# First layer: q and k of the first head pair projected from x times the norm's vector, with the root applied to the products; squares on GpSimd

## The diff under test

In layer 0, rows of x are multiplied by the norm's vector alone (VectorE rows 0 to 2, ScalarE rows 3 to 7; all eight on VectorE for the first chunk) into `hs`, and q and k of the first pair are projected from that. The reciprocal root is also written to SBUF (`tA`, `tB`), and VectorE multiplies the products by it in PSUM ahead of their eviction. Then `scale_rows` writes the full norm over the same rows of `hs`, for v and everything later; TensorE projects v of the first pair and k of the second one chunk behind. For the last chunk the full norm is written in attention's steps 1 to 4, and its v and second k are projected in attention. GpSimd takes the squares of chunks 1 to 3. Two weight tiles are loaded ahead of x, two more after its first chunk, the one-hot rows and the rest between and behind the squares; most of the small vectors (`pv`) come after x, whose pieces are now contiguous in HBM. PSUM bank 6 is free to attention's fillers from step 1 on and bank 7 from step 5.

```diff
@@ -74,7 +74,7 @@
             w0.append(("v", nxt, 2))
-            w1 = [("v", nxt, 3)] + ks[:3] + us[1]
+            w1 = [("v", 0, 3)] * ((l, m) == (0, 0)) + [("v", nxt, 3)] + ks[:3] + us[1]
             w2 = ks[3:] + [("q", nxt, 2), ("q", nxt, 0), ("gA", nxt, 2), ("q", nxt, 1)] + us[2]
@@ -125,7 +125,7 @@
     waiting = []
-    empty = {6: 0, 7: 0}
+    empty = {6: 1, 7: 5} if l == 0 else {6: 0, 7: 0}
     held = {}
@@ -471,18 +471,27 @@
+            refill(2)
             g.dma_start(out=cb[:, :], in_=cb_d).then_inc(cb_in, lands(cb_in, "cb"))
             pool.wait_ge("x", 0, 3)
-            refill(4)
-            pool.wait_ge("x", 3, 3)
-            refill(RING - 4)
+            refill(2)
             g.dma_start(out=kz[64:72, :, :, :], in_=oh_d).then_inc(oh_in, lands(oh_in, "oh", 0))
+            for c in range(1, NCH):
+                for j in range(4):
+                    if c >= 2:
+                        pool.wait_ge("stat", 0, c - 2)
+                    pool.wait_ge("x", c, j)
+                    g.tensor_tensor(sq[:, c % 2, 2 * j:2 * j + 2, :], xs[:, c, 2 * j:2 * j + 2, :],
+                                    xs[:, c, 2 * j:2 * j + 2, :], ALU.mult).then_inc(pool.sem, pool.mark("sq", 0, c, j))
+                if c == 2:
+                    refill(1)
+            refill(RING - 5)
             g.dma_start(out=wpl[:, :, :, :], in_=w_pool_d).then_inc(wpl_in, lands(wpl_in, "wpl"))
...
                     g.dma_start(out=kz[64:72, :, :, :], in_=oh_d).then_inc(oh_in, lands(oh_in, "oh", l))
-                done = {(l, "q", 0), (l, "k", 0), (l, "v", 0)}
+                done = {(l, "q", 0), (l, "k", 0)} if l == 0 else {(l, "q", 0), (l, "k", 0), (l, "v", 0)}
                 for item in [("start",)] + orders[l]:
@@ -503,11 +512,12 @@
             s = sp.e
-            s.dma_start(out=pv[:, :], in_=pvec_d).then_inc(pv_in, lands(pv_in, "pv"))
+            s.dma_start(out=pv[:, 0:PV_CW0], in_=pvec_d[:, 0:PV_CW0]).then_inc(pv0_in, lands(pv0_in, "pv first"))
             for c in range(NCH):
                 for j in range(4):
-                    s.dma_start(out=xs[:, c, 2 * j:2 * j + 2, :], in_=x_d[c, :, 2 * j:2 * j + 2, :]).then_inc(
+                    s.dma_start(out=xs[:, c, 2 * j:2 * j + 2, :], in_=x_d[c, j]).then_inc(
                         x_in[c][j], lands(x_in[c][j], "x", c, j))
+            s.dma_start(out=pv[:, PV_CW0:], in_=pvec_d[:, PV_CW0:]).then_inc(pv_in, lands(pv_in, "pv"))
             for l in range(L):
@@ -595,12 +605,40 @@
+            def first_projections():
+
+                for c in range(NCH):
+                    bq = FIRST_BANKS["q", c]
+                    wq, wk = weights(0, "q", 0), weights(0, "k", 0)
+                    claim(bq, "q", 0, 0, c)
+                    claim(bq + 1, "k", 0, 0, c)
+                    for kc in range(8):
+                        pe.wait_ge("xg", c, kc)
+                        ins = t.matmul(bank(bq), wq[:, kc, :], hs[:, c, kc, :], start=(kc == 0), stop=(kc == 7))
+                        if kc == 7:
+                            ins.then_inc(pe.sem, pe.mark("Pq", 0, 0, c))
+                        ins = t.matmul(bank(bq + 1), wk[:, kc, :], hs[:, c, kc, :], start=(kc == 0), stop=(kc == 7))
+                        if kc == 7:
+                            ins.then_inc(pe.sem, pe.mark("Pk", 0, 0, c))
+                    if c == 3:
+                        used(0, "q", 0)
+                        used(0, "k", 0)
+                    stat(0, c)
+                    if c > 0:
+                        bv = FIRST_BANKS["v", c - 1]
+                        w = weights(0, "v", 0)
+                        claim(bv, "v", 0, 0, c - 1)
+                        project_v(w, 0, c - 1, bv, 0, 4).then_inc(pe.sem, pe.mark("Pv", 0, 0, c - 1))
+                        w = weights(0, "k", 1)
+                        claim(bv + 1, "k", 0, 1, c - 1, also=("k other", 0, 1, c - 1))
+                        project(w, 0, c - 1, bv + 1).then_inc(pe.sem, pe.mark("Pk", 0, 1, c - 1))
+
             def mixer(l):
...
                 use = 0
-                for c in range(NCH):
-                    if l == 0 and c < 3:
-                        stat(n, c + 1)
+                if l == 0:
+                    first_projections()
+                for c in range(NCH if l > 0 else 0):
                     for kind in ("q", "k", "v"):
@@ -610,15 +648,8 @@
                             used(l, kind, 0)
-                    if l > 0 and c == 0:
+                    if c == 0:
                         stat(n, 3)
-                    if l == 0 and c == 2:
-                        w = weights(l, "k", 1)
-                        for c1 in range(3):
-                            claim(use % 6, "k", l, 1, c1, also=("k other", l, 1, c1))
-                            project(w, n, c1, use % 6).then_inc(pe.sem, pe.mark("Pk", l, 1, c1))
-                            use += 1
-                        use -= 3
                 for item in orders[l]:
@@ -819,11 +849,16 @@
                 b = 6 + c % 2
-                act.wait_ge("pv")
+                act.wait_ge("pv first")
                 act.wait_ge("stat", n, c)
...
                 act.wait_ge("log", n, c)
+                if n == 0:
+                    if c >= 2:
+                        act.wait_ge("k scaled", c - 2)
+                    a.activation((tA, tB)[c % 2][:, :], bank(b), AF.Exp, scale=-0.5).then_inc(
+                        act.sem, act.mark("rstd copy", c))
                 a.activation(bank(b), bank(b), AF.Exp, scale=-0.5).then_inc(act.sem, act.mark("rstd", n, c))
@@ -834,32 +869,56 @@
-            def first_squares(c):
+            def first_rows(c, *rows):
+                for kc in rows:
+                    act.wait_ge("x", c, kc // 2)
+                    a.activation(hs[:, c, kc, :], xs[:, c, kc, :], AF.Copy,
+                                 scale=pv[:, GCOL[0] + kc:GCOL[0] + kc + 1]).then_inc(act.sem, act.mark("xg", c, kc))
+
+            def second_keys(c):
+                act.wait_ge("Pk", 0, 1, c)
+                b = FIRST_BANKS["v", c] + 1
+                for h in range(2):
+                    a.activation(kz[0:64, 1, h, chunk(c)], bank(b)[h * 64:(h + 1) * 64, :], AF.Copy).then_inc(
+                        act.sem, act.mark("k other", 0, 1, c))
+
+            def first_evictions():
+
+                act.wait_ge("pv first")
+                a.activation(early[:, :], pv[:, PV_EPS:PV_EPS + 1], AF.Square)
                 for j in range(4):
-                    if c >= 2:
-                        act.wait_ge("stat", 0, c - 2)
-                    act.wait_ge("x", c, j)
-                    a.activation(sq[:, c % 2, 2 * j:2 * j + 2, :], xs[:, c, 2 * j:2 * j + 2, :], AF.Square).then_inc(
-                        act.sem, act.mark("sq", 0, c, j))
+                    act.wait_ge("x", 0, j)
+                    a.activation(sq[:, 0, 2 * j:2 * j + 2, :], xs[:, 0, 2 * j:2 * j + 2, :], AF.Square).then_inc(
+                        act.sem, act.mark("sq", 0, 0, j))
+                for c in range(NCH):
+                    root(0, c)
+                    b = FIRST_BANKS["q", c]
+                    if c < 3:
+                        first_rows(c + 1, 3, 4, 5)
+                    act.wait_ge("q scaled", c)
+                    for h in range(2):
+                        a.activation(qz[0:64, h, chunk(c)], bank(b)[h * 64:(h + 1) * 64, :], AF.Copy).then_inc(
+                            act.sem, act.mark("q" if h else "q half", 0, 0, c))
+                    if c < 3:
+                        first_rows(c + 1, 6, 7)
+                    act.wait_ge("k scaled", c)
+                    for h in range(2):
+                        a.activation(kz[0:64, 0, h, chunk(c)], bank(b + 1)[h * 64:(h + 1) * 64, :], AF.Copy).then_inc(
+                            act.sem, act.mark("k other", 0, 0, c))
+                    if c > 0:
+                        second_keys(c - 1)
...
                 n = MIX[l]
-                for c in range(NCH):
-                    if l == 0 and c < 3:
-                        first_squares(c + 1)
-                        root(0, c + 1)
+                if l == 0:
+                    first_evictions()
+                for c in range(NCH if l > 0 else 0):
                     act.wait_ge("Pq", l, 0, c)
...
                                      AF.Copy).then_inc(act.sem, act.mark("q" if h else "q half", l, 0, c))
-                    if l == 0 and c == 2:
-                        for c1 in range(3):
-                            act.wait_ge("Pk", l, 1, c1)
-                            for h in range(2):
-                                a.activation(kz[0:64, 1, h, chunk(c1)], bank(3 + c1)[h * 64:(h + 1) * 64, :],
-                                             AF.Copy).then_inc(act.sem, act.mark("k other", l, 1, c1))
-                    if l > 0 and c == 0:
+                    if c == 0:
                         root(n, 3)
@@ -953,7 +1010,7 @@
             def scale_rows(n, c, lo=0, hi=8):
```

(60 more changed lines are left out.)

## The computation

```python
def rms_norm(x, g):
    xf = x.astype(jnp.float32)
    y = xf * lax.rsqrt(jnp.mean(xf * xf, axis=-1, keepdims=True) + RMS_EPS)
    return (y * g.astype(jnp.float32)).astype(x.dtype)

for layer in range(DEPTH):
    h = rms_norm(x, norm_mix_g[layer])
    proj = h @ w_in[layer]                                     # (B,S,IN_WIDTH)
    q, k, v, u, gates = jnp.split(proj, splits, axis=-1)
    y_a = moba_attention(q.reshape(hs), k.reshape(hs), v.reshape(hs)) @ w_branch_a[layer]
    y_b = multiscale_pool(u, w_pool[layer], pool_scale[layer]) @ w_branch_b[layer]
    g = sigmoid(gates).reshape(B, S, 2, D_MODEL)
    x = x + (g[:, :, 0] * y_a + g[:, :, 1] * y_b) @ w_out[layer]
    h = rms_norm(x, norm_ffn_g[layer])
    x = x + conv_gated_mlp(h, w_up[layer], conv_w[layer], conv_b[layer], w_down[layer])
return rms_norm(x, norm_final_g)
```

## The kernel as it stood

| | us |
|---|---|
| times, three runs | 1840.38, 1889.41, 1925.73 (median 1889.41) |
| time of the profiled execution | 1840.38 |
| spans of its cores | 1836.3 to 1839.1 |
| span of the page's core | 1838.2 |
| PE busy | 1802.0 (98%) |
| DVE busy | 1130.9 (62%) |
| ACT busy | 842.5 (46%) |
| POOL busy | 448.5 (24%) |

### Profiler output for the unedited kernel

The page is one execution under the profiler, slowest core; times in us unless marked ns, Lnnn a source line. Parts: engine busy times, 40 slices in busy tenths (PEclk is TensorE's granted clock), DMA queues, the critical chain, the costliest instruction groups (busy, mean ns, idle before and its releaser), DMA issues.

```text
span 1838.2 us, 30347 instructions; the slowest of 8 cores (1836.3 to 1839.1 us)
## 1 busy us (share of the span) xinstructions
PE 1802.0 (98%) x11128; PEld 885.7 (48%) x11128; DVE 1130.9 (62%) x1627; ACT 842.5 (46%) x1008; POOL 448.5 (24%) x442
## 2 busy tenths in 40 slices
PE   5999999999999999999999999999999999999997
PEld 2666544444444444444466665444444444444443
DVE  5755743336777377567785657333477755765777
ACT  5688862224543044044448888322345412422444
POOL 1000000006433034034630000000354412421445
PEclk9999999999999999999999999999999999999999
DMA  8421212221422222322042221222222222222224
GB/s 218 65 33 27 44 30 35 35 35 18 70 35 41 40 35 31 50 37 35 11 71 32 35 32 31 35 35 35 35 47 38 44 41 32 41 38 41 33 31 183
DMA packets 59904, 84.39 MB, mean 46 GB/s; under 512 B 25568, under 2 KB 29792, under 8 KB 59744
## 3 DMA queue, kind: packets, MB, share of 16 engines
q0 software_dynamic: 33760, 60.40, 21.8%
q1 hardware_dynamic: 26000, 22.06, 4.2%
HBM read 129.44 MB, written 8.39 MB: 75 GB/s over the span
## 4 chain that ended last, share of the span: by engine, by line
PE 93%; DVE 2%; DMA 2%; issue 1%; SPq 1%; ACT 1%; POOL 0%; DVEq 0%; POOLq 0%; ACTq 0%
PE ps L587 52%; PE ps L771 15%; PE ps L642 6%; PE ps L756 6%; PE ps L661 4%; PE ps L727 3%; PE ps L734 3%; PE ps L594 3%; DMA xs<-xt 2%; SPq L509 1%; DVE hs L966 1%; DVE tv L1202 1%; DVE yst L966 0%; PE ps L706 0%; PE ps L577 0%
## 5 line engine op out<-in xcount | busy, mean ns | idle before, releaser
L587 PE MATMUL ps<-hs,ring 128*128 128x512 bf16 x4608 | 1049.6, 380 | 2.2 <-DVE gm L1104 1.6
L587 PEld LDWEIGHTS ps<-hs,ring 128*128 128x128 bf16 x4608 | 447.7, 98 | 535.3 <-issue 8.9
L873 ACT ACTIVATE Pt<-ps 128x1024 bf16<-128x1024 f32 (+1 forms) x320 | 279.3, 895 | 64.9 <-PE ps L642 57.6
L771 PE MATMUL ps<-hid,ring 128*128 128x512 bf16 x1408 | 305.9, 379 | 0.0
L1202 DVE SCALAR_TENSOR_TENSOR tg<-ps,pv,tg 128x1024 f32<-128x1024 f32 (+2 forms) x176 | 225.8, 1283 | 91.9 <-ACT tg L931 82.3
L443 POOL TENSOR_TENSOR hid<-tg,tv 128x1024 bf16<-128x1024 f32 x82 | 193.1, 2354 | 356.5 <-DVE tv L1202 347.8
L1202 DVE SCALAR_TENSOR_TENSOR tv<-ps,pv,tv 128x1024 f32<-128x1024 f32 (+2 forms) x176 | 225.8, 1283 | 69.8 <-ACT tv L931 60.2
L931 ACT ACTIVATE tg<-ps,pv 128x1024 f32<-128x1024 f32 x88 | 106.0, 1204 | 320.4 <-PE ps L587 320.4
L771 PEld LDWEIGHTS ps<-hid,ring 128*128 128x128 bf16 x1408 | 137.4, 98 | 166.5 <-issue 2.0
L931 ACT ACTIVATE tv<-ps,pv 128x1024 f32<-128x1024 f32 x88 | 106.0, 1205 | 183.9 <-PE ps L587 183.9
L642 PE MATMUL ps<-qz,kz 72*128 72x512 bf16 (+3 forms) x640 | 169.9, 346 | 0.4 <-ACT Pt L873 0.4
(11 more groups left out here) (84 smaller groups left out, 1255.6 us busy)
## 6 DMA issues: line engine op xcount, KB each, us to landing
ring<-w_up POOLq DMA_DIRECT2D x88, 256.0 KB, 4.1
ring<-w_in POOLq DMA_DIRECT2D x64, 256.0 KB, 4.9
xs<-xt SPq DMA_DIRECT2D x16, 512.0 KB, 18.1
yt<-yst SPq DMA_DIRECT2D x16, 512.0 KB, 2.7
ring<-w_down POOLq DMA_DIRECT2D x32, 224.0 KB, 4.1
ring<-w_ab POOLq DMA_DIRECT2D x16, 256.0 KB, 4.0
ring<-w_out POOLq DMA_DIRECT2D x16, 256.0 KB, 4.9
ring<-w_down POOLq DMA_DIRECT2D x16, 256.0 KB, 4.4
```

Source lines behind the costliest of these rows:

```text
L587: ins = t.matmul(bank(b), w[:, kc, :], hs[:, c, kc, :], start=(kc == 0), stop=(kc == 7))
L771: ins = t.matmul(bank(b), w[:, kc, :], hid[:, kc, chunk(c)], start=(kc == 0), stop=(kc == hi - lo - 1))
L873: a.activation(Pt[:, pi, 0:w], ps[:, sl * 1024:sl * 1024 + w], AF.Exp, scale=0.125).then_inc(act.sem, act.mark("E", l, s))
```

## A guess before measuring

GpSimd's squares were to bound the stage ahead of attention; 8.7 us gained there, less 1.95 for v and about 1 for a PSUM bank, left some 6: 1840.4 - 6 = 1834.4 us, range 1827 to 1902.

## Measured

The kernel now needs 0.77% more time.

The changed kernel is slower. It takes 1855.32 us in the median, and its time over that of the kernel before is 1.0077 (95% interval 1.0059 to 1.0095), some 14 us. The profiled execution took 1854.3 us against 1840.38. The ratios, not the medians, leave out executions in which one die ran at a lower clock. The forecast was 6 us less.

What follows compares the result with a forecast made beforehand.

Steps and rivals of the forecast that it cites:

- VectorE's loop stays near 11 us a chunk: Ahead of attention, VectorE's loop, with three raw rows and two products of 0.69 us, stays near 11 us a chunk.
- GpSimd is the new limit, its squares ending near 47 us: Ahead of attention, GpSimd's 12 squares at 2.35 us (28.2 us) start about 18.5, end near 47 and set the limit.
- first exponential at 53.5 us: At attention's start, root (1.9 us), product of q (0.7) and six ScalarE copies (3.6) follow the squares; 8.7 us earlier.
- 3 us lost in attention: In layer 0's attention, later v costs TensorE 1.95 us, a PSUM bank without filler in five steps about 1 us.
- The strongest way to the other side: Ahead of attention, GpSimd's squares beside VectorE's traffic take 3.5 us (42 in all); attention starts at 66, time 1846 us.

## Review

### Why the prediction was wrong

**The sign was wrong, and the main cause is a stall that the sum did not have.** The forecast was 6 us faster; the kernel became 14 us slower (1854.3 against 1840.38 in the profiled executions, ratio 1.0077 with interval 1.0059 to 1.0095). About 10 us is VectorE standing still beside GpSimd; the rest of the miss of 20 us is attention, 9.2 us longer instead of 3, and a first stage that even without the stall is ready 3.7 us later than the sum had it (first exponential at 57.2 instead of 53.5). VectorE's multiply of a 128x512 f32 row in SBUF by a column takes 0.48 us alone; while GpSimd's squares of x follow on one another it hardly gets through, and two rows took 8.1 us each, the time of four squares. Two stretches of three rows took 10.5 us each on the slowest core. The root's products of q and k stand behind them in VectorE's order, TensorE waited 10.9 us for the rows, and the first scores came at 66.9 us instead of 61.6. With nine of these rows on ScalarE and nothing else altered, the kernel took 1844.06 us (ratio to the kernel before 1.0024) and its cores, formerly 9.6 us apart, lay within 2.0. With the rows left on VectorE and the squares cut to 16 of 512 columns, none of the rows took over 0.56 us and the one execution took 1840.79.

The Trainium skill says in "SBUF — State Buffer", section "Who interferes with whom", that VectorE's two-port modes and GpSimd exclude each other for whole instructions, and that a VectorE instruction with at most one SBUF input outside those modes does not contend. The trace agrees on the second: eight rows of the full norm, root in PSUM, took 5.34 us with squares beside them, and 5.36 in the kernel before without. If the raw row runs in such a mode, which no run shows, it would by the first wait for one square, 1.9 us; it waited through four, although by the recorded starts it had begun 0.33 us ahead of them (19.69 against 20.02), and the measurement decides.

**Step: "VectorE's loop stays near 11 us a chunk".** This is the step that failed first. From one chunk's root times q to the next VectorE took 17.5 us, then 9.4 and 8.3, and ahead of the first it had already stood still for some 9 us. I had priced three rows by their length alone; the last chunk's, with GpSimd done, did take 1.26 us.

**Step: GpSimd is the new limit, its squares ending near 47 us.** The role was wrong, and the time (47.0) was right by luck. They cost 1.93 us each, not the 2.35 of the product in the gated MLP that I sized them by, 5 us less in all; a start 1.5 us later, 3.6 us of waiting for x and 0.6 for a DMA's issue made up for it. No engine's idle time in the trace ends with them.

**Step: first exponential at 53.5 us.** It was 69.4. Without the stall (rows on ScalarE) it is 57.2 on the slowest core and up to 59.6 on others. There the squares are done at 44.7 us, but ScalarE takes up the last root only at 51.2: the root, eight rows and six copies keep it busy without a pause from 30.4 us on, 10.4 us a chunk, so the path went through ScalarE and not through the squares. Even the repaired stage reaches its first scores only 5 us before the old one (56.6 against 61.6 on the latest cores).

**Step: 3 us lost in attention (1.95 for v, 1 for a closed PSUM bank).** The term was mis-sized: attention of layer 0 takes 192.1 us instead of 182.9 in the mean of the cores, 9.2 more, and much the same whether a core stood still long or not (191.7 to 192.7). With the last chunk's norm and v back ahead of attention, PSUM bank 7 open from the start with them and nothing else altered, it took 182.5 to 184.9, but began 7 us later on the slowest core (73.3), and the kernel took 1853.5 us. Where it goes is seen on core 1 of the kernel before, where attention starts at 59.4 us, in stretches of 5 us (length, then busy time and count of TensorE, its weight loads, VectorE, ScalarE, GpSimd; granted clock; DMA share, GB/s):

```profile
55.00:60.00 5.00, 5.00 (x49) 3.25 (x47) 2.66 (x4) 1.21 (x4) 1.06 (x2) 1.00 0.39 57
60.00:65.00 5.00, 4.36 (x68) 3.52 (x67) 4.53 (x16) 3.92 (x6) 0.53 (x1) 1.00 0.67 103
65.00:70.00 5.00, 5.00 (x90) 4.19 (x88) 2.21 (x7) 4.02 (x5) 0.00 (x0) 1.00 0.05 12
```

and on core 1 of the kernel with the rows on ScalarE, where it starts at 54.7:

```profile
55.00:60.00 5.00, 2.08 (x17) 0.81 (x15) 3.29 (x7) 4.33 (x8) 0.00 (x0) 0.74 0.63 103
60.00:65.00 5.00, 2.98 (x26) 2.69 (x26) 5.00 (x11) 0.85 (x2) 0.00 (x0) 0.50 0.00 0
65.00:70.00 5.00, 5.00 (x60) 3.92 (x59) 3.25 (x11) 2.75 (x3) 0.00 (x0) 0.73 0.05 10
```

In these stretches TensorE idles 4.9 us instead of 0.6, since ScalarE still copies k when attention starts (2.9 us) and VectorE's mask of the block scores stands behind rows of norm (2.0). Behind that idle time the granted clock is 0.50, the lower of its two levels (1.2 instead of 2.4 GHz); some 6.8 us of work done there (busy time by the share of each stretch at the low level) cost 3.4 us more than at full clock. With 1.95 us for v that is 4.3 + 3.4 + 1.95 = 9.65, and attention is 9.6 us longer on this core (192.5 against 182.9). The split between waits and clock is an estimate from such rows; no run separated them, but two more cores bear it out. In the changed kernel on its slowest core (4.8 us more idle, 5.6 us of work at the lower clock) the sum gives 9.6 us and 9.6 were measured; with the rows on ScalarE on the slowest core (4.1 and 10.8 us) it gives 11.5, and attention is 11.4 us longer there than in the mean before (194.3 against 182.9). No run shows the 1 us that the sum had for the bank. Moving the rows four steps later only exchanged waits (attention 192.6 us in the mean of the cores, against 192.1), and moving two ScalarE copies behind the second exponential as well brought it to 191.3.

**The strongest way to the other side** had the right meeting and the wrong loser: GpSimd's squares were to be slowed by VectorE to 3.5 us, for 1846 us. They took 1.89 us in the median and 2.1 at most, and VectorE paid. That 1855 us still lies within the range is no merit of the sum: its upper side was the spread of the kernel before.

**What stays open:** with the rows on ScalarE and the last chunk's norm and v back ahead of attention the kernel is still 4 to 5 us slower than before (ratio 1.0028, 1.0017 to 1.0039). Its first scores come at 62.9 to 64.2 us against 58.9 to 61.6, which accounts for 2.6 us on the latest cores; ScalarE's 10.4 us a chunk are the likely reason, and no run took them apart. On three cores, the slowest among them, attention is also 1.6 us longer (184.5 us), and the clock is the likely cause. The slowest core's TensorE did only 0.95 us of work between 55 and 60 us, ahead of the scores at 64.0, and the granted clock was 0.50 from 60 to 65 us and 0.56 from 65 to 70. On a core where attention takes 182.9 us, the clock is 0.57 and then 1.00 in these stretches; within attention 5.0 us of work ran at the lower clock on the slowest core and 1.2 on that one, which by half the difference is 1.9 us. Later start (2.4 us on the slowest core) and longer attention (1.6) come to 4.0 us, and its span is 3.6 us over that of the slowest core before (1842.7 against 1839.1).

### What to carry to other kernels

Before moving work to GpSimd, list what VectorE does in the same microseconds, and look at each operation's form and not only its length: a short fast multiply from SBUF to SBUF (0.48 us alone) stood still through four and five GpSimd instructions here, while a longer one that reads PSUM (0.74 us) passed. When a stage is brought forward, check that every engine at its end is free too: a start 8.6 us earlier was worth nothing, as the queues of ScalarE and VectorE, and TensorE's clock after its idle time, took it back. An engine group whose mean is three times its median is the first thing to open in a trace.

### What the runs showed of the hardware

- A VectorE multiply by a column, 128x512 f32 to bf16 in SBUF, takes 0.48 us alone and up to 8.1 us on the slowest core (9.9 on another) beside back-to-back GpSimd squares; GpSimd's own instructions were hardly longer for it (1.89 us in the median, 2.1 at most, against 1.93 at most where no such row met them). A row got in when GpSimd paused, as on core 5 at the 0.6 us of a weight DMA's issue, and once without a recorded pause, between the fourth and fifth of five squares on the slowest core. By the recorded starts, beginning first did not help: the two rows of 8.1 us began 0.33 and 0.36 us ahead of the run of squares that held them (19.69 against 20.02, 39.20 against 39.56), the one of 9.9 us 0.34.
- Whether a row met such a gap differed from core to core: cores running the same program ended 9.6 us apart, where those of the kernel before lie within 2.8, and in other executions other cores were the late ones. Small differences in when x landed are the likely reason; no run varied them.
- GpSimd squares 128x1024 f32 to bf16 in 1.9 us, where its product of two different f32 tensors of that size, in the gated MLP, takes 2.35. No run tells whether the second input or VectorE's work beside it makes the difference.
